# Hybrid decoder layer: query projections of the attention one head ahead, K/V stores on another queue, softmax sums on VectorE

**Trace summary.** The page is one execution under the profiler, slowest core; times in us unless marked ns, Lnnn a source line. Parts: engine busy times, 40 slices in busy tenths (PEclk is TensorE's granted clock), DMA queues, the critical chain, the costliest instruction groups (busy, mean ns, idle before and its releaser), DMA issues.

```text
span 8757.3 us, 129291 instructions; the slowest of 8 cores (8668.4 to 8757.3 us)
## 1 busy us (share of the span) xinstructions
PE 6672.5 (76%) x32410; PEld 3409.3 (39%) x32808; DVE 3533.8 (40%) x9272; ACT 2899.9 (33%) x7203; POOL 1073.8 (12%) x2011
## 2 busy tenths in 40 slices
PE   5276387769867888769877798678986689867798
PEld 2144133543345233633446233452334523446233
DVE  1165224653276224642266222762226612266212
ACT  1043122432144313433144321444215443144341
POOL 0112100220011100220012100111001110012100
PEclk9676698779877888779887898779987789877787
DMA  9922643014310343013410243102431023410223
GB/s 156 124 41 33 98 129 109 17 32 124 119 41 11 84 124 104 4 41 105 135 54 2 61 120 122 41 11 64 125 115 41 11 64 109 137 44 2 61 74 105
DMA packets 292690, 655.21 MB, mean 75 GB/s; under 512 B 37520, under 2 KB 119568, under 8 KB 291984
## 3 DMA queue, kind: packets, MB, share of 16 engines
q1 hardware_dynamic: 260128, 555.61, 22.3%
q0 software_dynamic: 31856, 91.29, 6.8%
HBM read 670.90 MB, written 91.26 MB: 87 GB/s over the span
## 4 chain that ended last, share of the span: by engine, by line
PE 64%; DVE 9%; issue 8%; DMA 7%; ACT 5%; POOL 5%; another core or an unknown queue 2%; DVEq 0%; POOLq 0%; ACTq 0%; SPq 0%
PE ps L515 32%; PE ps L501 8%; PE ps L474 7%; PE ps L478 7%; PE ps L488 7%; DMA wbf<-w 4%; POOL arena L518 3%; DVE arena L532 3%; ACT arena L544 2%; DVE arena L518 1%; DVE arena L453 1%; DMA kcache<-arena 1%; DMA arena<-x 1%; POOL vcache L293 1%
## 5 line engine op out<-in xcount | busy, mean ns | idle before, releaser
L515 PE MATMUL ps<-arena 128*128 128x128 f32 (+2 forms) x12449 | 2068.4, 296 | 83.8 <-ACT arena L544 21.3
L515 PEld LDWEIGHTS ps<-arena 128*128 128x128 f32 (+1 forms) x12544 | 1364.6, 171 | 545.4 <-issue 393.5
L544 ACT ACTIVATE arena<-ps 128x512 bf16<-128x512 f32 (+6 forms) x1824 | 922.0, 525 | 1067.9 <-PE ps L515 606.0
L501 PE MATMUL ps<-uT,ring 128*128 128x512 bf16 x3443 | 908.8, 421 | 85.5 <-DMA ring<-wbf 75.6
L508 ACT COPY arena<-ps 128x128 f32<-128x128 f32 (+3 forms) x2040 | 538.5, 265 | 1259.8 <-PE ps L515 405.8
L474 PE MATMUL ps<-uT,ring 128*128 128x512 bf16 x2758 | 719.3, 395 | 154.3 <-DVE uT L456 95.3
L518 DVE TENSOR_TENSOR arena<-ps,arena 128x128 f32<-128x128 f32 (+3 forms) x2240 | 633.9, 324 | 387.1 <-PE ps L515 259.0
L518 POOL TENSOR_TENSOR arena<-arena 128x512 bf16<-128x512 bf16 (+2 forms) x256 | 292.1, 1151 | 3572.4 <-PE ps L515 1422.1
L515 PE MATMUL ps<-arena,cstb 128*128 128x512 bf16 (+3 forms) x1277 | 484.8, 380 | 274.8 <-POOL arena L518 234.1
L478 PE MATMUL ps<-uT,ring 128*128 128x512 bf16 x2762 | 690.9, 392 | 3.2 <-issue 0.4
L482 DVE TENSOR_TENSOR arena<-ps,arena 128x512 bf16<-128x512 f32 x352 | 243.5, 692 | 1064.4 <-PE ps L478 974.5
(11 more groups left out here) (105 smaller groups left out, 5816.4 us busy)
## 6 DMA issues: line engine op xcount, KB each, us to landing
ring<-wbf SPq DMA_DIRECT2D x368, 512.0 KB, 3.7
ring<-wbf SPq DMA_DIRECT2D x624, 256.0 KB, 2.7
ring<-wbf SPq DMA_DIRECT2D x128, 704.0 KB, 4.1
wbf<-w POOLq DMA_DIRECT2D x110, 512.0 KB, 42.9
arena<-kcache SPq DMA_DIRECT2D x288, 128.0 KB, 2.4
arena<-vcache SPq DMA_DIRECT2D x288, 128.0 KB, 2.5
arena<-x SPq DMA_DIRECT2D x32, 512.0 KB, 5.2
out<-arena POOLq DMA_DIRECT2D x32, 512.0 KB, 3.5
```

Source lines behind the costliest of these rows:

```text
L501: op("pe", lambda e, w=w, rhs=rhs, kc=kc, po=po: e.matmul(po.ap, w.ap, rhs.ap, start=(kc == 0), stop=(kc == nk - 1)), [w, rhs], [pout])
L515: op("pe", lambda e: e.matmul(out.ap, lhsT.ap, rhs.ap, start=start, stop=stop), [lhsT, rhs], [out])
L544: op("act", lambda e: e.activation(out=out.ap, in_=a.ap, func=func, **kw), rd, wr)
```

**Starting point.**

| what | before |
|---|---|
| two timed runs | 8769.42 and 9085.63 us |
| the profiled execution's own time | 8758.87 us |
| its span on the slowest core (the others 8668.4 and up) | 8757.3 us |
| TensorE matmul busy | 6672.5 us, 76% |
| VectorE busy | 3533.8 us, 40% |
| ScalarE busy | 2899.9 us, 33% |
| GpSimd busy | 1073.8 us, 12% |
| share of the chain that ended last: TensorE / VectorE / DMA | 64% / 9% / 7% |
| mean granted TensorE clock of that core | 0.825 |

**Computes.**

```python
q = (rms_norm(qd, q_a_norm) @ w_q_up).reshape(b, t, 8, 128 + 64)
q_nope, q_pe = q[..., :128], q[..., 128:]
c_kv, k_pe = kvd[..., :256], kvd[..., 256:]
kv = (rms_norm(c_kv, kv_a_norm) @ w_kv_up).reshape(b, t, 8, 128 + 128)
k_nope, v = kv[..., :128], kv[..., 128:]
q_pe = apply_rope(q_pe, cos, sin);  k_pe = apply_rope(k_pe, cos, sin)
s = (einsum('bqhd,bkhd->bhqk', q_nope, k_nope) + einsum('bqhr,bkr->bhqk', q_pe, k_pe)) * scale
p = softmax(where(key <= query, s, -inf)).astype(v.dtype)      # 8 heads, causal over 4096 keys
o = einsum('bhqk,bkhd->bqhd', p, v)
```

**Patch.** The queries of head h+1 are projected ahead of the evacuation of head h, in two sets of three PSUM banks and two sets of rotary tiles. The stores of K and V are issued by ScalarE's queue instead of GpSimd's. The ones matmul of each step is replaced by an addition on VectorE into one of two f32 tiles of the head (two heads' tiles rotate); two f32 ones matmuls of 512 columns at the end of the head sum them over partitions.

```diff
+            racc = [AR.alloc(TG, F32) for _ in range(4)]
...
-                dma("pool", V(kc_d[h, :, t0:t0 + TG], kc_m[h], t0, t0 + TG, BF16), ks)
+                dma("act", V(kc_d[h, :, t0:t0 + TG], kc_m[h], t0, t0 + TG, BF16), ks)
...
-                        dma("pool", V(vc_d[hh, :, tile_i, :], vc_m[hh], tile_i, tile_i + 1, BF16), vs.c(j * 128, (j + 1) * 128))
+                        dma("act", V(vc_d[hh, :, tile_i, :], vc_m[hh], tile_i, tile_i + 1, BF16), vs.c(j * 128, (j + 1) * 128))
+            def q_proj(h):
+                u = load_unit(f"q_up{h}")
+                b0 = 3 * (h % 2)
+                proj_chunk(u, 3, qdn, ps[b0], mcols=128, ucol0=0, ustride=256)
+                proj_chunk(u, 3, qdn, ps[b0 + 1], mcols=64, ucol0=128, ustride=256)
+                proj_chunk(u, 3, qdn, ps[b0 + 2], mcols=64, ucol0=192, ustride=256)
+
+            def q_evac(h):
+                b0 = 3 * (h % 2)
+                ta, tb = t12[h % 2]
+                act(QnopeT[h], ps[b0], AF.Copy, scale=SCALE)
+                stt(P64(ta), ps[b0 + 1].p(0, 64), SCALE, c2, ALU.mult, ALU.mult)
+                stt(P64(tb), ps[b0 + 2].p(0, 64), SCALE, s2, ALU.mult, ALU.mult)
+                tt("pool", P64(QropeT[h]), P64(ta), P64(tb), ALU.add)
+
+            t12 = [(t1, t2), (AR.alloc(TG, F32), AR.alloc(TG, F32))]
+            q_proj(0)
             for h in range(NH):
-                u = load_unit(f"q_up{h}")
-                Pn = ps[0]
-                proj_chunk(u, 3, qdn, Pn, mcols=128, ucol0=0, ustride=256)
-                act(QnopeT[h], Pn, AF.Copy, scale=SCALE)
-                P1 = ps[1]
-                P2 = ps[2]
-                proj_chunk(u, 3, qdn, P1, mcols=64, ucol0=128, ustride=256)
-                proj_chunk(u, 3, qdn, P2, mcols=64, ucol0=192, ustride=256)
-                stt(P64(t1), P1.p(0, 64), SCALE, c2, ALU.mult, ALU.mult)
-                stt(P64(t2), P2.p(0, 64), SCALE, s2, ALU.mult, ALU.mult)
-                tt("pool", P64(QropeT[h]), P64(t1), P64(t2), ALU.add)
+                if h + 1 < NH:
+                    q_proj(h + 1)
+                q_evac(h)
...
-                mm(LB.c(q0, TG), ones_b, pb_, kt == 0, kt == nkt - 1)
+                ra = racc[(h % 2) * 2 + (kt % 2)]
+                if kt < 2:
+                    if q0 > 0:
+                        z_ = ra.c(0, q0)
+                        op("dve", lambda e: e.memset(z_.ap, 0.0), [], [z_])
+                    cp("dve", ra.c(q0, TG), pb_)
+                else:
+                    tt("dve", ra.c(q0, TG), ra.c(q0, TG), pb_, ALU.add)
                 if kt == nkt - 1:
+                    mm(LB, ones_f, racc[(h % 2) * 2], True, False)
+                    mm(LB, ones_f, racc[(h % 2) * 2 + 1], False, True)
                     op("dve", lambda e: e.reciprocal(rl.ap, LB.ap), [LB], [rl])
                     tt("dve", oBT[h], OB, rl, ALU.mult)
```

**Forecast.** TensorE was taken to set the pace in attention, which would come out near zero; 50 and 65 us won ahead of it, about 115 us off 8765, gave 8650 us, range 8470 to 8830 us.

**After the run.** Slower: a run takes 4.9% more time than it did.

The kernel became slower: 1.0487 times the time before, 95% interval 1.039 to 1.0584. In some executions of any kernel the cores of one die show a lower granted clock and take some per cent longer, so, unless said otherwise, times here are of executions without that, and readings of a profile are of core 2, on the die that was free of it (span 8668.4 us before, 9021.2 us after). Core 2 is the fastest core of both profiles: it shows 353 us of a loss that is about 425 us for the slowest core.

What follows compares the result with a forecast made beforehand.

Steps and rivals of the forecast that it cites:

- Attention comes out near zero: All attention: 190 to 230 us saved in the steps against 200 to 260 us lost at the heads' ends.
- The wait at a head's end: Attention: exp runs three steps ahead, then waits behind VectorE's reciprocal and multiply, about 2 us for each of 64 heads.
- The price of the f32 matmuls and the last addition's wait: Heads' ends in attention: two f32 matmuls and waiting for the last addition add an estimated 1.5 us.
- The gain of a step: Attention steps: removing the ones matmul saves 0.18 to 0.22 us for each of about 1056 full-size equivalents.
- The first group's heads: Attention, first group and next two: VectorE becomes the limit and a head gets 2 to 3.5 us longer.
- The first group ahead of attention: Before first group's attention: K stores avoid the weight conversions; K, V and most query work is hidden, 50 us saved.
- The other groups ahead of attention: Before other groups' attention: stores save about 5 us per group, pipelined queries 4 us per group; 65 us together.
- The strongest way to the other side: Attention: additions behind the reciprocal stop exp 4 us or more per head; 250 us or more lost, 8950 us; slower: 0.11.

**Why the prediction was wrong.**

**The main cause of the outcome is TensorE's granted clock in attention.** On core 2 it was at 2.4 GHz throughout before the change (on no core were more than 24 us lower); afterwards 1003 of 1699 us of its attention were at 1.2 GHz, where a step takes 1.51 us instead of 0.93 us. At 0.93 us a step those 1003 us would be about 618 (an estimate), so the clock is about 385 of the 444 us that attention lost.

Two things of the change make it together. At each head's start the additions stand behind the reciprocal on VectorE, the three exp tiles run out, and TensorE waits about 2 us; in groups 2 to 8 the clock fell during that wait or within 2 us of its end in 50 of 56 heads, the wait for a group's first exp counted in. And a step of three matmuls with pauses for exp, in place of four, mostly doesn't bring it back: of the seven rises in the last group six came while the next f32 matmuls ran or within 2 us of their end (in other groups it also came back soon after some falls). With 8 exp tiles in place of 3, the same work and no wait, the kernel took 8639.19 us instead of 9114.75 us and more, and attention 1281 us with 137 us at 1.2 GHz. With 3 tiles and an unused ones matmul added to every step, it took 8864.22 us: on core 2 the clock still fell 39 times in attention, but was back within 7 us each time, against 58 times with 17.3 us on the mean in the changed kernel. The first repairs the fall, the second the recovery.

With no sums at all, no wait for VectorE at the heads' ends and three matmuls a step, all falls on core 2 came within 2 us of TensorE's 1.6 us wait for a group's first exp, and still 449 of 1236 us of attention were at 1.2 GHz. Why the sparser step doesn't bring the clock back stays open.

This case's trace agrees with what the Trainium skill says in "TensorE: Matmul & The Clock Gate", section "A second HAM failure mode: psum-queue depth-cycling": in another kernel, one that cycled through PSUM banks, short idle times between groups of matmuls made the clock go back and forth between its two levels, and the loss was in throughput. Here it was 418 us of attention for the same work (3 exp tiles against 8).

Point by point:

- *Attention was summed at one clock.* The prediction took all its prices (0.18 to 0.22 us won for a step, 2 us and 1.5 us lost at a head's end) from rows of a stretch at 2.4 GHz and asked nowhere whether TensorE would keep that level with a quarter of its work gone. "Attention comes out near zero" is the step that failed: 444 us were lost on core 2. At a clock that stays up it would have been off by less: about 1314 us (1699 less the 385), 59 us longer than before. With 8 tiles, where the wait is gone too, attention is 26 us longer than before (1281 against 1255).
- *The wait at a head's end* was predicted at 2 us for the right reason, and measured 1.65 to 2.18 us in the last group. It was priced as its own length, 130 us for 64 heads. Its real price was the half clock that followed it.
- *The price of the f32 matmuls and the last addition's wait* was put at 1.5 us. The f32 matmuls alone take 1.94 us at 2.4 GHz and 3.73 us at 1.2 GHz, and more than half of them ran at the low level, as the head before them did.
- *The gain of a step* was put at 0.18 to 0.22 us. Without sums of any kind two steps in turn took 0.86 and 0.95 us; with the additions the mean is 0.93 us against 1.08, so about 0.15 us is won. The additions do take the 0.69 us that was assumed.
- *The first group's heads* were to get 2 to 3.5 us longer. They got 4.3 us longer on the mean (74.8 against 40.1 us for eight), part of it f32 matmuls at the low clock. The reason was half right: the loop goes through VectorE, but exp and the f32 matmuls are in it too.
- *The first group ahead of attention* was to save 50 us and saved 20 (216.2 to 196.5 us). The stores are no longer in the queue of the weight conversions, but their data still move while the conversions do: single V stores took 29 and 36 us, and the staging tiles wait for them.
- *The other groups ahead of attention* were to save 65 us and saved 72. Of the last group's 12 us, 5 come from the stores (27.3 to 22.3 us from the first K store to the first query matmul), the rest from the queries' pipeline. With these two parts alone, without the change of the sums, cores took 8580 to 8587 us against 8647 to 8691 us.
- *The strongest way to the other side*, 4 us of stopped exp at every head, didn't happen; exp stopped for about 2 us. The time went past its 8950 us by a mechanism that wasn't on the list.

**What to carry to other kernels.**

Before taking matmuls out of a loop in which TensorE is nearly always busy, look at what the granted clock of that stretch is, and price the loop at both levels: here a quarter less work won about 0.15 us a step at 2.4 GHz and lost 0.43 us a step where the clock went to 1.2 GHz. When work moves to another engine, look for the long instruction on that engine (a 3.4 us reciprocal) that will stand ahead of it, and give the loop enough buffers to run past it: five more tiles of 1 KB per partition were worth 475 us or more. A store on another queue isn't free of the traffic of the first.

**What the runs showed of the hardware that was not expected.**

- Steps of three 512-column matmuls with pauses between them held whichever level they were at: 442 us at 2.4 GHz in two groups and 133 us at 1.2 GHz in another, in one execution of one kernel.
- The falls came after waits of TensorE as short as 1.62 us (the first exp, with 8 tiles) and 1.93 us (a head's start, with 3). With four matmuls a step, waits of about 1.67 us at the heads' starts were followed by falls too, 31 of 56 times, but they cost 178 us at the low level over the whole attention instead of 1003.
- Two f32 matmuls of 512 columns, long and without pause, ran at, or just before, six of the seven rises of the clock in the attention of the last group. They aren't needed for a rise: in the kernel without sums, 22 of 27 rises in groups 2 to 8 over the eight cores came in the last key tiles of a head, where steps are shorter and have the mask's matmul more. In the changed kernel these tiles stand just ahead of the f32 matmuls, so the two can't be told apart there.
- An issue of a store from ScalarE's queue took 0.33 to 0.46 us, not much less than the 0.54 us of GpSimd's; eight of them make 3.7 us of ScalarE's own time for each V tile, so the V part still took 4.7 us a tile against 4.9 us.
